# Order of the second head pair's values and the pool outputs, one transfer for the samples' pool state, and dense row tiles for 256-token groups

## What was changed

Three things are changed. The pool outputs are issued behind the values of head pair 1 instead of ahead of them. The samples' pool state leaves in one transfer of the whole tile, 512 numbers a partition, instead of four that skip one number in 16; the host drops the extra number. The tiles x, xr and Y are laid out so that a piece of 4 chunks of n tokens is one run of 4n numbers a partition for every n, also where n is 256 or 260; the pieces of the input, of the first residual and of its sum are moved with flat descriptions on both sides. The store of the second sum keeps its destination, which lies by chunks of all tokens. GpSimd's wait ahead of the weights wxo, and SyncE's last one, which counted five pool transfers, count two.

```diff
@@ -170,6 +170,11 @@
     return ap[:, 16 * lo + 4 * q * n:16 * lo + 4 * q * n + 4 * n].rearrange("p (c t) -> p c t", t=n)
+
+
+def _flat(ap, lo, n, q):
+
+    return ap[:, 16 * lo + 4 * q * n:16 * lo + 4 * q * n + 4 * n]
 
@@ -241,7 +246,7 @@
         self.o_y = do("o_y", (128, 16 * NT)); self.o_k = do("o_k", (1024, NT)); self.o_v = do("o_v", (1024, 1024))
-        self.o_vs = do("o_vs", (128, 32)); self.o_pool = do("o_pool", (128, 120)); self.o_pools = do("o_pools", (128, 8, 4, 15))
+        self.o_vs = do("o_vs", (128, 32)); self.o_pool = do("o_pool", (128, 120)); self.o_pools = do("o_pools", (128, 512))
         self.o_mk = do("o_mk", (512, 256)); self.o_mv = do("o_mv", (256, 512))
@@ -299,7 +304,7 @@
                    sb("hT2", [128, 16, 260], BF16, H + 25056), sb("hT3", [128, 16, 256], BF16, R + 58368)]
-        self.x = [sb("x%d" % i, [128, 4, 384], F32, R + 6144 * i) for i in range(8)]
+        self.x = [sb("x%d" % i, [128, 1536], F32, R + 6144 * i) for i in range(8)]
         self.cst = [sb("cst%d" % i, [128, 2, 384], F32, R + 49152 + 3072 * i) for i in range(2)]
@@ -357,7 +362,7 @@
         self.wxo = [sb("wxo%d" % i, [128, 4, 4, 128], BF16, wt[i]) for i in range(4)]
-        self.Y2 = [sb("Y%d" % i, [128, 16, 260], F32, H + 16640 * i) for i in range(2)]
+        self.Y2 = [sb("Y%d" % i, [128, 4, 1040], F32, H + 16640 * i) for i in range(2)]
         o = R
@@ -366,7 +371,7 @@
         self.rs2 = [sb("rsp%d" % i, [128, 260], F32, o + 1056 * i) for i in range(3)]; o += 3168
-        self.xr = [sb("xr%d" % i, [128, 4, 260], F32, o + 4160 * i) for i in range(2)]; o += 8320
+        self.xr = [sb("xr%d" % i, [128, 1040], F32, o + 4160 * i) for i in range(2)]; o += 8320
         self.sme = sb("sme", [128, 4, 4, 2], BF16, o); o += 64
@@ -614,6 +619,19 @@
         self.lnx = mk("mem_log_of_sum"); self.rcx = mk("mem_reciprocals")
+
+    def rows(self, tile, n):
+
+        return tile[:, 0:4 * n].rearrange("p (c t) -> p c t", t=n)
+
+    def y2(self, kind, g, q):
+
+        n = GP[g][1] - GP[g][0]
+        return self.Y2[(self.WO_Y if kind == "WO" else self.XO_Y)[g]][:, q, 0:4 * n]
+
+    def y4(self, kind, g, q):
+
+        return self.y2(kind, g, q).rearrange("p (c t) -> p c t", c=4)
 
...
@@ -1298,11 +1316,10 @@
         n = GP[g][1] - GP[g][0]
-        y = self.Y2[(self.WO_Y if kind == "WO" else self.XO_Y)[g]]
         if dc % 4 == 0:
             self.y_free(act, (kind, g), dc)
         act.wait_ge(*self.mm(kind, g, dc))
-        act.activation(out=y[:, dc, 0:n], in_=self.bk((kind, g, dc))[:, 0:n], func=AF.Copy).then_inc(self.evA.up(self.unit[kind, g, dc]), 1)
+        act.activation(out=self.y4(kind, g, dc // 4)[:, dc % 4, :], in_=self.bk((kind, g, dc))[:, 0:n], func=AF.Copy).then_inc(self.evA.up(self.unit[kind, g, dc]), 1)
 
...
@@ -1735,17 +1750,16 @@
         sk = {"1": "s1", "2": "s3"}[kind]
-        y = self.Y2[(self.WO_Y if kind == "1" else self.XO_Y)[g]]
         k = 4 * self.updates.index((kind, g)) + q
         gain = {"1": "g_mix_post", "2": "g_mem_post"}[kind]
         if q == 0:
             dve.wait_ge(*self.rsd((sk, g)))
-        yq = y[:, 4 * q:4 * q + 4, 0:n]
+        yq = self.y4("WO" if kind == "1" else "XO", g, q)
         dve.tensor_tensor(out=yq, in0=yq, in1=self.root_of(sk, g)[:, 0:n].unsqueeze(1).to_broadcast([128, 4, n]), op=ALU.mult).then_inc(self.nrm.up(kind, g, q), 1)
         dve.wait_ge(*self.nrm(kind, g, q))
         dve.wait_ge(*self.d_xr[k % 2](k))
         for c in range(4):
-            i = dve.scalar_tensor_tensor(out=y[:, 4 * q + c, 0:n], in0=y[:, 4 * q + c, 0:n], scalar=self.gain(gain, 4 * q + c), in1=self.xr[k % 2][:, c, 0:n],
+            i = dve.scalar_tensor_tensor(out=yq[:, c, :], in0=yq[:, c, :], scalar=self.gain(gain, 4 * q + c), in1=self.xr[k % 2][:, c * n:(c + 1) * n],
                                          op0=ALU.mult, op1=ALU.add)
...
@@ -1962,7 +1975,7 @@
         g.wait_ge(*self.pv(last[7]))
-        g.wait_ge(*self.d_po(4))
+        g.wait_ge(*self.d_po(1))
         for i in range(4):
@@ -2006,7 +2019,6 @@
         self.sp_queries()
-        self.sp_pool()
         self.sp_att()
@@ -2015,7 +2027,7 @@
         d = {"p": self.xp, "m": self.xm, "mem": self.memx}[src]
-        self.nc.sync.dma_start(out=self.x[slot][:, :, 0:n], in_=_piece(d, lo, n, q)).then_inc(self.d_x[slot].up(g, q), 16)
+        self.nc.sync.dma_start(out=self.x[slot][:, 0:4 * n], in_=_flat(d, lo, n, q)).then_inc(self.d_x[slot].up(g, q), 16)
 
@@ -2104,9 +2116,8 @@
         sp.wait_ge(*self.ukp(UORD[7], 1))
-        for s in range(4):
-            sp.dma_start(out=self.o_pools[:, :, s, :], in_=self.spT[:, :, s, 1:16]).then_inc(self.d_po.up(s), 16)
-        sp.dma_start(out=self.o_pool, in_=self.upo[:, :, :].rearrange("p c k -> p (c k)")).then_inc(self.d_po.up(4), 16)
+        sp.dma_start(out=self.o_pools, in_=self.spT[:, :, :, :].rearrange("p c s k -> p (c s k)")).then_inc(self.d_po.up(0), 16)
+        sp.dma_start(out=self.o_pool, in_=self.upo[:, :, :].rearrange("p c k -> p (c k)")).then_inc(self.d_po.up(1), 16)
 
@@ -2164,6 +2175,7 @@
         self.sp_values(1)
+        self.sp_pool()
 
@@ -2180,7 +2192,7 @@
         src = self.xm_r if kind == "1" else self.x1_d
-        sp.dma_start(out=self.xr[k % 2][:, :, 0:hi - lo], in_=_piece(src, lo, hi - lo, q)).then_inc(self.d_xr[k % 2].up(k), 16)
+        sp.dma_start(out=self.xr[k % 2][:, 0:4 * (hi - lo)], in_=_flat(src, lo, hi - lo, q)).then_inc(self.d_xr[k % 2].up(k), 16)
 
@@ -2192,14 +2204,13 @@
             lo, hi = GP[g]
-            y = self.Y2[(self.WO_Y if kind == "1" else self.XO_Y)[g]]
             sp.wait_ge(*self.nx(kind, g, q))
             if k + 2 < 32:
                 self.sp_row(k + 2)
             if kind == "1":
-                sp.dma_start(out=_piece(self.x1_d, lo, hi - lo, q), in_=y[:, 4 * q:4 * q + 4, 0:hi - lo]).then_inc(self.d_x1[q].up(g), 16)
+                sp.dma_start(out=_flat(self.x1_d, lo, hi - lo, q), in_=self.y2("WO", g, q)).then_inc(self.d_x1[q].up(g), 16)
             else:
-                sp.dma_start(out=self.x2_d[:, 4 * q:4 * q + 4, lo:hi], in_=y[:, 4 * q:4 * q + 4, 0:hi - lo]).then_inc(self.d_x2[q].up(g), 16)
+                sp.dma_start(out=self.x2_d[:, 4 * q:4 * q + 4, lo:hi], in_=self.y4("XO", g, q)).then_inc(self.d_x2[q].up(g), 16)
 
@@ -2229,7 +2240,7 @@
         sp.wait_ge(*self.d_vs())
-        sp.wait_ge(*self.d_po(4))
+        sp.wait_ge(*self.d_po(1))
         sp.wait_ge(*self.d_y[0](10))
@@ -2284,7 +2295,7 @@
         v_s[0, c4, 0] = np.asarray(r["o_vs"]).reshape(128, 8, 4).transpose(2, 1, 0)
-        pool_s[0, c4] = np.asarray(r["o_pools"]).reshape(128, 8, 4, 15).transpose(2, 3, 1, 0).reshape(4, 15, 1024)
+        pool_s[0, c4] = np.asarray(r["o_pools"]).reshape(128, 8, 4, 16)[:, :, :, 1:].transpose(2, 3, 1, 0).reshape(4, 15, 1024)
         if half == 1:
```

More of the change, by code:

```diff
@@ L1129, in act_squares @@
             act.wait_ge(*self.stq(("a", g - 1), q + 2))
-        act.activation(out=self.sq[q % 2][:, :, 0:n], in_=self.x[slot][:, :, 0:n], func=AF.Square).then_inc(self.sqd.up(("a", g), q), 1)
+        act.activation(out=self.sq[q % 2][:, :, 0:n], in_=self.rows(self.x[slot], n), func=AF.Square).then_inc(self.sqd.up(("a", g), q), 1)
     def act_proj_root(self, g):
@@ L1314, in act_rsq @@
         if kind in ("s1", "s3"):
-            y = self.Y2[(self.WO_Y if kind == "s1" else self.XO_Y)[g]]
             act.wait_ge(*self.evA(self.unit["WO" if kind == "s1" else "XO", g, 4 * q + 3]))
         else:
-            y = self.Y2[(self.WO_Y if kind == "s2" else self.XO_Y)[g]]
             act.wait_ge(*self.nx("1" if kind == "s2" else "2", g, q))
-        act.activation(out=self.sq2[k % 2][:, :, 0:n], in_=y[:, 4 * q:4 * q + 4, 0:n], func=AF.Square).then_inc(self.sqd.up((kind, g), q), 1)
+        act.activation(out=self.sq2[k % 2][:, :, 0:n], in_=self.y4("WO" if kind in ("s1", "s2") else "XO", g, q), func=AF.Square).then_inc(self.sqd.up((kind, g), q), 1)
     def act_rroot(self, kind, g):
@@ L1542, in dve_scaled @@
             c = 4 * q + k
-            i = dve.scalar_tensor_tensor(out=h[:, c, :], in0=self.x[slot][:, k, 0:n], scalar=self.gain(gain, c), in1=self.rs[g % 2][:, 0:n],
+            i = dve.scalar_tensor_tensor(out=h[:, c, :], in0=self.x[slot][:, k * n:(k + 1) * n], scalar=self.gain(gain, c), in1=self.rs[g % 2][:, 0:n],
                                          op0=ALU.mult, op1=ALU.mult)
@@ L1757, in dve_next @@
         sk = {"2": "s2", "3": "s4"}[kind]
-        y = self.Y2[(self.WO_Y if kind == "2" else self.XO_Y)[g]]
         gain = {"2": "g_mem_pre", "3": "g_ffn_pre"}[kind]
@@ L1766, in dve_next @@
             dst = self.h2[:, c, 0:n] if kind == "2" else self.mixed[:, c, lo:hi]
-            i = dve.scalar_tensor_tensor(out=dst, in0=y[:, c, 0:n], scalar=self.gain(gain, c), in1=self.root_of(sk, g)[:, 0:n], op0=ALU.mult, op1=ALU.mult)
```

(1 more changed line is left out.)

## The program it belongs to

```python
# one layer, cut to what matters
proj = rmsnorm(x, g_mix_pre) @ w_in                    # 2048 -> [pool 1024 | q 1024 | k 1024 | v 1024]
u = proj[..., :1024]; q, k, v = 8 heads of 128
q, k = rope(q, pos), rope(k, pos)
pool_out, pool_state = pool_mix(u, prev, pos, w_pool, pool_scale)   # windows 2/4/8/16; state: last 15 rows of u
attn = dilated_attention(q, k, v)                      # branches (128,1), (512,4), (2048,16)
mixed = concat([pool_out, attn])
x = x + rmsnorm(mixed @ w_out, g_mix_post)
x = x + rmsnorm(memory_attention(rmsnorm(x, g_mem_pre), mem_k, mem_v, w_xq, w_xo), g_mem_post)
hf = square(relu(rmsnorm(x, g_ffn_pre) @ w_ff1))       # 2048 -> 8192
x = x + rmsnorm(hf @ w_ff2, g_ffn_post)
return x, pool_state, new_k, new_v                     # for the prompt and for the samples
```

## Baseline

| | before |
|---|---|
| median of 3 runs | 1760.03 us (1759.7 to 1971.75) |
| span of the profiled execution (slowest core) | 1761.1 us |
| spans of the 8 cores | 1742.1 to 1761.1 us |
| TensorE matmul busy | 1614.2 us (92%) |
| VectorE busy | 678.7 us (39%) |
| ScalarE busy | 533.5 us (30%) |
| chain that ended last | PE 80%, DMA 8%, DVE 6%, ACT 2%, issue 2%, SPq 1% |
| DMA packets | 103527, 216.58 MB, of them 77264 under 2 KB, 10832 under 512 B |

### Profiler output for the unedited kernel

The page is one execution under the profiler, slowest core; times in us unless marked ns, Lnnn a source line. Parts: engine busy times, 40 slices in busy tenths (PEclk is TensorE's granted clock), DMA queues, the critical chain, the costliest instruction groups (busy, mean ns, idle before and its releaser), DMA issues.

```text
span 1761.1 us, 32178 instructions; the slowest of 8 cores (1742.1 to 1761.1 us)
## 1 busy us (share of the span) xinstructions
PE 1614.2 (92%) x11952; PEld 1100.5 (62%) x11952; DVE 678.7 (39%) x1374; ACT 533.5 (30%) x1022; POOL 71.8 (4%) x142
## 2 busy tenths in 40 slices
PE   4599999998878998976999999999999999999994
PEld 1256564565667876754676666666666666666663
DVE  2103331206544244654500543345433553335157
ACT  2123321111356446555545112211122112221221
POOL 1000000201101000000000000000000000000000
PEclk9699999999989999988999999999999999999997
DMA  9925565995898433589455424243342434424245
GB/s 212 180 79 189 158 136 170 180 208 106 143 231 155 122 117 97 132 214 221 108 102 115 92 53 96 55 91 78 67 96 49 96 61 84 84 61 96 90 131 164
DMA packets 103527, 216.58 MB, mean 123 GB/s; under 512 B 10832, under 2 KB 77264, under 8 KB 98896
## 3 DMA queue, kind: packets, MB, share of 16 engines
q0 software_dynamic: 18064, 112.18, 34.7%
q1 hardware_dynamic: 85312, 102.34, 19.9%
HBM read 283.23 MB, written 41.33 MB: 184 GB/s over the span
## 4 chain that ended last, share of the span: by engine, by line
PE 80%; DMA 8%; DVE 6%; ACT 2%; issue 2%; SPq 1%; POOL 0%; DVEq 0%; ACTq 0%; POOLq 0%
PE bank L1046 25%; PE bank L1077 21%; PE bank L688 7%; PE bank L876 6%; PE bank L675 5%; PE bank L1091 4%; PE bank L765 3%; PE bank L748 2%; PE bank L660 2%; DMA wall<-w_in_l 2%; DMA x_scr<-Y 2%; DVE hT L1543 1%; DMA x<-xp 1%; DMA xr<-xm_r 1%; SPq L2108 1%
## 5 line engine op out<-in xcount | busy, mean ns | idle before, releaser
L1046 PE MATMUL bank<-mixed,w 128*128 128x384 bf16 (+1 forms) x3072 | 451.6, 309 | 0.0
L1046 PEld LDWEIGHTS bank<-mixed,w 128*128 128x128 bf16 x3072 | 299.8, 98 | 147.3 <-issue 1.7
L1077 PE MATMUL bank<-hid,w 128*128 128x384 bf16 (+1 forms) x2496 | 364.7, 308 | 0.0
L1077 PEld LDWEIGHTS bank<-hid,w 128*128 128x128 bf16 x2496 | 243.1, 97 | 119.5
L1859 DVE TENSOR_TENSOR YA<-YA,bank 128x384 f32<-128x384 f32 (+1 forms) x288 | 138.5, 509 | 436.4 <-PE bank L1077 427.0
L1480 ACT ACTIVATE rl<-bank 128x384 f32<-128x384 f32 (+1 forms) x192 | 87.7, 457 | 573.8 <-PE bank L1046 573.8
L675 PE MATMUL bank<-hT,wall 128*128 128x384 bf16 (+2 forms) x832 | 136.4, 324 | 31.5 <-DMA wall<-w_in_l 16.0
L1859 DVE TENSOR_TENSOR YB<-YB,bank 128x384 f32<-128x384 f32 (+1 forms) x288 | 138.4, 509 | 28.8 <-PE bank L1077 19.6
L675 PEld LDWEIGHTS bank<-hT,wall 128*128 128x128 bf16 x832 | 83.6, 102 | 82.0 <-issue 50.0
L876 PE MATMUL bank<-mixed,wo 128*128 128x256 bf16 (+1 forms) x1024 | 119.6, 276 | 3.1 <-DVE mixed L1717 3.1
L688 PE MATMUL bank<-wall,hT 128*128 128x512 bf16 x544 | 120.4, 383 | 0.0
(11 more groups left out here) (156 smaller groups left out, 1217.9 us busy)
## 6 DMA issues: line engine op xcount, KB each, us to landing
w<-w_ff_l POOLq DMA_DIRECT2D x29, 2048.0 KB, 13.0
wall<-w_in_l POOLq DMA_DIRECT2D x32, 512.0 KB, 19.2
x_scr<-Y SPq DMA_DIRECT2D x24, 512.0 KB, 6.6
wo<-w_out_l POOLq DMA_DIRECT2D x16, 512.0 KB, 14.1
x<-xp SPq DMA_DIRECT2D x8, 768.0 KB, 11.2
x<-xm SPq DMA_DIRECT2D x8, 768.0 KB, 7.0
xr<-xm_r SPq DMA_DIRECT2D x12, 512.0 KB, 5.3
xr<-x_scr SPq DMA_DIRECT2D x12, 512.0 KB, 6.6
```

Source lines behind the costliest of these rows:

```text
L1046: m = pe.matmul(out=bk[:, 0:hi - lo], lhsT=w[:, ft, c, :], rhs=self.mixed[:, c, lo:hi], start=(c == 0), stop=(c == 15))
L1077: m = pe.matmul(out=bk[:, 0:hi - lo], lhsT=self.w2[k % 4][:, cc, dc * 128:(dc + 1) * 128], rhs=self.hid[j % 3][:, cc, lo:hi], start=(cc == ...
```

## Forecast, written ahead of the run

No one engine alone was taken to bound the kernel: TensorE is mostly busy but twice runs dry because of transfers. The terms 10.9 + 1.5 + 7 = 19 us gave 1741 us, range 1729 to 1752 us.

## Timing with the edit

Run time stayed within half a per cent, down by 0.39%.

The changed kernel takes 0.9961 of the time before, 95% interval 0.9950 to 0.9973. The lowest times of this comparison are 1753.56 us after and 1759.7 us before, the medians of all 9 executions of each 1757.12 and 1762.37 us. By the ratio the change brought 0.0039 x 1762 = 6.9 us.

The account below looks back on a forecast made before the run.

Parts of the forecast that it names:

- First step: Second head pair: value requests go out about 20 us sooner, saving TensorE's whole 10.9 us wait, plus 1.5 us by clock.
- Second step: End of cross-attention: 4 KB runs get row pieces through sooner beside feed-forward weights, saving 7 of 34.6 us of waits.
- Third step: Feed-forward stage behind the cross-attention: it is TensorE's and has no slack to eat the gain; no size of its own.
- Fourth step: Output projection or feed-forward start: weight loads pushed back on full DMA engines, a 25 us wait, ending near 1773 us.

## Review

### Why the prediction was right in its direction and wrong in its size

The prediction was 1741 us, a gain of 19 us, with a range of 1729 to 1752 us. The ratio 0.9961 is a gain of 6.9 us, which puts the kernel at about 1753 us, outside that range. The lowest measured time is 1753.56 us.

**The main cause of the gain is the form of the pool state's transfer.** Before, four transfers moved the samples' pool state in 4096 pieces of 60 bytes. One dense transfer in their place, with nothing else changed, took 0.9946 of the time before (interval 0.9928 to 0.9965), and the attention stage fell from 92.1 to 82.1 us. The whole change has 82.8 us there. The intervals of the two ratios overlap: one of the three parts does all that can be measured of the whole.

**First step: asking for the second head pair's values ahead of the pool outputs lets them go out 20 us sooner, which saves TensorE's 10.9 us wait, and 1 to 2 us more by the clock.** The wait did go, and so did the low clock: the stretch with the idle had a granted clock of 0.80; after the change it was 1.00, the upper level of 2.4 GHz throughout. The size, 12.4 us, was taken from the slowest core alone; over the cores the stage gained 9.3 us, most of it idle time of TensorE (18.1 us before, 10.4 after). Its busy time for the same matmuls fell by 2 us, from 74.4 to 72.3, which is the clock's part and was sized rightly (medians of each). The cause named for it was wrong. With the order changed alone the stage took 93.9 us, where before it took 92.1, and the two lowest executions took 1760.34 and 1761.84 us, against a lowest of 1758.94 us for the kernel before. The values were asked for 19 us sooner there, as forecast, and the pair's wait went. But the five pool outputs still held SyncE for 23.4 us of issuing (16.8 us before; medians of the cores), now ahead of the third pair's values. TensorE idled there (7.3 to 8.1 us on three cores) and in issue time (idle for which the profile shows no wait). With the dense transfer alone the pool outputs took SyncE 0.8 us, ahead of both pairs' values. A hold of SyncE is no loss by itself: in the whole change one request for the third pair's values held it for 12.4 to 14.8 us on every core, and TensorE waited for none of these values. The 8.16 us of one issue, which the prediction had quoted, was the row to ask about: what makes one issue so long, and whom does it hold next?

How much of the idle came from SyncE being held, and how much from 4096 short packets beside the instruction queue's packets and the weights on full DMA engines, is open. Issue time (median 5.3 us before, 7.3 us with the order alone, 2.9 us with the dense transfer alone) speaks for some of the second. So do four cores of the kernel with the order alone, on which TensorE waited for no values and still had 7.8 to 14.6 us of it, and the longest packet of the instruction queues, which took 3.9 us there and 2.1 us with the dense transfer alone. But this is not shown: no run took the pieces away from SyncE and left them on the engines.

The Trainium skill, in "DMA: Bandwidth & Descriptors", section "Specifications", gives 512 bytes as the least transfer for line rate. The trace agrees in kind: the 60-byte packets of the kernel before took 34 ns each in the mean on core 4, 1.8 bytes a ns, where its 1 KB packets moved 17 to 19 bytes a ns.

**Second step: dense row tiles let pieces through sooner and save 7 us of the 34.6 us of waits at the end of cross-attention.** This term was the larger part of the miss, 7 us forecast and none found: dense tiles alone took 1.0002 of the time before (0.9988 to 1.0017). Half of its reasoning held. Some pieces did land sooner on the full DMA engines: the second row piece of the third group's second sum landed 26.1 us after its request, where before it took 31.1 us, and the third store of the second group after 25.2 us, where before it took 33.0 us (medians of the cores, here and below). What the step did not ask was which transfer TensorE waits for last. It was the last store of the second group's second sum, which frees the tile for the last group's outputs. Its runs stayed at 1 KB, and it landed 35.1 us after its request, where before it took 31.9 us. Both before and after, the first feed-forward matmul started 3.0 us behind that landing, so what the other pieces gained was lost in waiting for the last. The prediction had noted those short runs and still credited 7 us. And the stage is not bound by that store alone: stored in 4 KB runs as well (the scratch then holds the numbers in other places), it landed after 20.1 us, and the feed-forward stage began only 3.2 us sooner, behind a chain of evictions and squares.

Most of the waits are there because weights fill the engines. With the feed-forward weights asked for after the cross-attention outputs, row waits on one core fell from 30.5 to 6.6 us and the outputs were done 10 us sooner, but on that core TensorE then waited 20.8 us for the first weights and the kernel took 1.0037 of the time before. That traffic has to be moved at some time, and over 40 us close ahead of the feed-forward stage the DMA engines were at 1.02 of their time in the whole change.

Long runs saved the engines no time for the same bytes. Between 60 and 150 us after the output projection's start, where the engines were busy for about 0.35 of their time, a 1 KB packet took 55 ns before and a 4 KB packet 221 ns after, four times as long (means, core 4). What changes is the share that the rows' queue gets. The weights move in 4 KB packets. From 231 to 246 us after the output projection's start, with both queues busy, a core moved 500 weight packets and 634 row packets before, and 401 and 374 with every row transfer in 4 KB runs (medians of the cores). The rows went at 43 GB/s before, 47 in the whole change and 102 with the second sum flat as well, the weights at 136, 129 and 110. The Trainium skill, in "DMA: Bandwidth & Descriptors", section "Queues, rings and completion order", says that an engine goes round its queues packet by packet, with several descriptors to such a packet. By that rule a queue with longer runs gets a larger share of the bytes. The traces fit it: 1.3 row packets went to one of the weights with short runs, and 0.9 with long ones. No row shows how many runs make up one turn.

**Third step: the feed-forward stage has no slack and eats nothing.** This holds: from its start to the end of the kernel the cores took 932.9 us before and 934.4 us after (medians; 931.3 to 933.8 us in the kernels with parts of the change). That stretch, 1.5 us longer, and the stage ahead of it, from the output projection on, which took 267.4 us in place of 265.0, take the 9.3 us down to 5.4; the attention stage also began 1.8 us earlier in the profiled execution, for which no part of the change is known to be the cause. The 2.4 us are the last store of the second group: it landed 262.2 us after the output projection's start before and 264.5 us after, and the feed-forward stage began 3.0 us behind it each time. Why it landed later is open. It is not a fixed price of the dense tiles: alone they brought the landing to 260.6 us and made the stage 1.6 us shorter, on top of the other two parts they made it 2.0 us longer.

**Fourth step, the way to a slower end: missing weights at the output projection or the feed-forward stage.** The prediction had weight loads pushed back by earlier values and faster row pieces, and a wait of 25 us for them. It did not happen: in the trace after, no core shows a wait of TensorE for a transfer from the output projection to the end.

### What to carry to other kernels

Mend transfers in pieces of some tens of bytes before moving them out of the way: the pool outputs held their issuing engine for 16.8 us in front of the second pair's values, and for 23.4 us in front of the third's when they were only moved. A wait on one core sizes a gain badly (12.4 us forecast from the slowest core, 9.3 us over all), so read it on every core. Where several transfers share full DMA engines, ask for the one that the bounding engine waits for last, and what chain takes over when it is gone. Longer runs of the same bytes, 4 KB in place of 1 KB, brought a larger share of full engines here and saved no engine time.

### What the runs showed of the hardware that was not expected

SyncE was held in the issue of a 1 KB-run store for 11.9 us (median of the cores, 14.3 us at most) when the engines were full, and for 0.6 us once the row pieces were in 4 KB runs. On core 4 before:

```profile
L2202 SPq DMA_DIRECT2D x_scr<-Y x1: 14304/14304/14304, 795.6 to 795.6; - x1
...
DMA to landing us min/median/max: 30.5/30.5/30.5
```

Yet without the hold that store landed no sooner: 31.9 us after its request with the hold, 35.1 us without. No row shows a cost of that hold. At the pool state, with holds of 4.3 and 8.9 us in the last two of its four issues (medians of the cores), taking away the holds and the pieces together gave 9 to 10 us of the attention stage.
